# Finishing the first norm in two feature halves, and moving the decay projection behind the first value chunk

**Trace summary.** How to read it: one execution, slowest core, us unless ns; L and a number is a source line. 1 busy time by engine, 2 the same in 40 slices (tenths; PEclk the granted TensorE clock), 3 DMA queues, 4 the chain that set the end, 5 groups by cost and what they waited for, 6 DMA issues and landing times.

```text
span 1356.5 us, 17846 instructions
## 1 busy us (share of the span) xinstructions
PE 1322.9 (98%) x7272; PEld 1113.8 (82%) x7272; DVE 1007.2 (74%) x1193; ACT 691.5 (51%) x907; POOL 80.7 (6%) x144
## 2 busy tenths in 40 slices
PE   6999999999999999999999999999999999999997
PEld 2796888888877888888898778888889977888886
DVE  4998788998897887656874444888887445788886
ACT  3733554444647554444534443656555455656653
POOL 0212101110112100000000000000000000000000
PEclk9999999999999999999999999999999999999999
DMA  9896478886680567554465434455554631445540
GB/s 376 354 351 217 156 287 313 315 313 248 249 325 32 202 249 252 213 186 171 158 212 202 156 125 155 156 190 212 188 186 148 226 125 71 147 164 215 208 158 32
DMA packets 46978, 279.62 MB, mean 206 GB/s; under 512 B 5360, under 2 KB 5744, under 8 KB 19888
## 3 DMA queue, kind: packets, MB, share of 16 engines
q1 hardware_dynamic: 33984, 231.57, 47.0%
q0 software_dynamic: 12912, 46.90, 9.3%
HBM read 277.40 MB, written 1.05 MB: 205 GB/s over the span
## 4 chain that ended last, share of the span: by engine, by line
PE 82%; DVE 11%; DMA 3%; ACT 2%; issue 2%; SPq 0%; POOL 0%; DVEq 0%; ACTq 0%
PE ps L1866 29%; PE ps L2047 18%; PE ps L2045 8%; PE ps L1926 7%; PE ps L1965 5%; DVE w_lo L1110 2%; DVE acc L1120 2%; PE ps L2029 2%; PE ps L2030 2%; PE ps L2031 2%; DMA ada<-in_ada_w 2%; DMA early_a<-in_ada_w 1%; PE ps L2050 1%; PE ps L1948 1%; PE ps L2094 1%
## 5 line engine op out<-in xcount | busy, mean ns | idle before, releaser
L1110 DVE TENSOR_TENSOR w_lo<-raw,w_hi 128x2048 fp32r<-128x2048 f32 x209 | 476.0, 2288 | 136.8 <-ACT w_hi L666 136.1
L666 ACT ACTIVATE w_hi<-raw 128x2048 fp32r<-128x2048 f32 x209 | 397.6, 1910 | 146.9 <-PE ps L1866 96.2
L2047 PE MATMUL ps<-h_both,w_hi 128*128 128x512 f32 x1024 | 358.6, 397 | 0.4 <-issue 0.4
L2045 PE MATMUL ps<-h_both,w_lo 128*128 128x256 f32 x896 | 249.9, 279 | 0.0
L2047 PEld LDWEIGHTS ps<-h_both,w_hi 128*128 128x128 f32 x1024 | 186.6, 188 | 37.6 <-issue 1.2
L2045 PEld LDWEIGHTS ps<-h_both,w_lo 128*128 128x128 f32 x896 | 168.9, 189 | 5.8
L1866 PE MATMUL ps<-w_hi,h_both 128*128 128x512 f32 x592 | 169.0, 392 | 0.0
L1866 PEld LDWEIGHTS ps<-w_hi,h_both 128*128 128x128 f32 x592 | 110.3, 188 | 23.9 <-issue 1.4
L1866 PE MATMUL ps<-w_hi,hid_lo 128*128 128x512 f32 x344 | 107.2, 393 | 0.0
L1866 PE MATMUL ps<-w_hi,hid_hi 128*128 128x512 f32 x344 | 107.0, 392 | 0.0
L1866 PE MATMUL ps<-w_lo,hid_hi 128*128 128x512 f32 x344 | 106.6, 391 | 0.0
(11 more groups left out here) (337 smaller groups left out, 1946.4 us busy)
## 6 DMA issues: line engine op xcount, KB each, us to landing
raw<-in_stream SPq DMA_DIRECT2D x209, 1024.0 KB, 4.9
ada<-in_ada_w POOLq DMA_DIRECT2D x80, 512.0 KB, 6.2
ada<-in_ada_w SPq DMA_DIRECT2D x4, 512.0 KB, 5.4
early_hi<-in_ada_w SPq DMA_DIRECT2D x4, 512.0 KB, 12.2
early_lo<-in_ada_w SPq DMA_DIRECT2D x4, 512.0 KB, 12.2
row<-in_gate_b POOLq DMA_DIRECT2D x4, 512.0 KB, 5.3
x<-in_x SPq DMA_DIRECT2D x1, 1024.0 KB, 8.3
early_a<-in_ada_w SPq DMA_DIRECT2D x2, 512.0 KB, 15.9
```

The source lines that it names most:

```text
L666: act.activation(w_hi[:, s, :], raw[:, s, :], ACT.Copy).then_inc(hi_done[s], 1)
L1110: dve.tensor_tensor(w_lo[:, s, :], raw[:, s, :], w_hi[:, s, :].bitcast(f32), ALU.subtract)\
L2045: pe.matmul(ps[:, bank + f, T:2 * T], wl, h_hi[:, kt, :], start=False, stop=False, skip_group_check=True)
L2047: last = pe.matmul(ps[:, bank + f, :], wh, h_both[:, :, kt, :], start=kt == 0, stop=kt == KT - 1)
```

**Timings so far.**

| what | before |
|---|---|
| median of three runs | 1361.9 us |
| profiled execution, its span | 1358.29 us, 1356.5 us |
| PE busy | 1322.9 us (98%) |
| DVE busy | 1007.2 us (74%) |
| ACT busy | 691.5 us (51%) |
| chain that ended last, by engine | PE 82%, DVE 11%, DMA 3%, ACT 2% |

**Reference program.**

```python
c_act = jax.nn.silu(c)
mod = c_act @ ada_w[0] + ada_b[0]
shift_t, scale_t, ... = split(mod, 6)
h = rmsnorm(x, norm_g[0, 0]) * (1.0 + scale_t) + shift_t
q, k, v, r, a_lr = split(h @ gla_w_in[0], ...)
log_a = log_sigmoid(a_lr @ w_a2 + b_a) / 16          # the decay
b = cumsum(log_a) per chunk of 64 tokens
q_dec = q * 128 ** -0.5 * exp(b);  k_intra = k * exp(-b);  k_state = k * exp(b_last - b)
```

**Change tried.** The shift's eight columns are made in two halves of four, into bank 0 and bank 1, each with its own semaphore and its own addition on VectorE; TensorE starts them once the scale has been read out of bank 1. ScalarE finishes feature pairs 0 and 1 behind the first half, then rounds the second half of chunk 0, then finishes pairs 2 and 3; it also rounds pair 0 itself. VectorE's stream follows the same order, and the low of chunk 1 comes ahead of its wait for the decay's projection. TensorE makes the first value chunk as soon as pair 0 is split, then the decay's projection, then value chunk 1, and then the expansion `z`.

```diff
-            def norm_rows(stage, scale_col, bias_col):
...
+            def first_pair(b):
+                act.wait_ge(tr_done, b + 1)
+                act.wait_ge(*((mod_done, 2) if b >= 2 else (shift_done, 1)))
+                for j in range(2):
+                    kt = 2 * b + j
+                    last = act.activation(h32[:, kt, :], ps[:, 4 + b, j * T:(j + 1) * T], ACT.Identity,
+                                          bias=mod[:, SH_T * KT + kt:SH_T * KT + kt + 1], scale=gsc[:, kt:kt + 1])
+                if b in (0, 3):
+                    ac.inc(last)
+                    act.wait_ge(act_chain, ac.n)
+                    last = act.activation(h_hi[:, 2 * b:2 * b + 2, :], h32[:, 2 * b:2 * b + 2, :], ACT.Copy)
+                last.then_inc(hh_done, 1)
...
             act.activation(w_hi[:, 0, 0:D], raw[:, 0, 0:D], ACT.Copy).then_inc(first_hi, 1)
+            act.wait_ge(gsc_done, 1)
+            first_pair(0)
+            first_pair(1)
             act.wait_ge(raw_in[0], 16)
             act.activation(w_hi[:, 0, D:2 * D], raw[:, 0, D:2 * D], ACT.Copy).then_inc(hi_done[0], 1)
-            act.wait_ge(gsc_done, 1)
-            act.wait_ge(mod_done, 2)
-            norm_rows(TR_N0, ...)
+            first_pair(2)
+            first_pair(3)
...
+            def finish_shift(half):
+                dve.wait_ge(*((ada_mm, 2) if half else (shift_mm, 1)))
+                some = slice(4 * half, 4 * half + 4)
+                last = dve.tensor_tensor(mod[:, some], ps[:, half, some], cols[:, ...], ALU.add)
+                last.then_inc(mod_done if half else shift_done, 1)
...
-            finish_early(SH_T, 0, 2)
+            finish_shift(0)
+            finish_shift(1)
             dve.wait_ge(first_hi, 1)
             dve.tensor_tensor(w_lo[:, 0, 0:D], raw[:, 0, 0:D], w_hi[:, 0, 0:D].bitcast(f32), ALU.subtract)
-            norm_split(TR_N0)
+                .then_inc(first_lo, 1)
+            split_pair(0)
+            split_pair(1)
             dve.wait_ge(hi_done[0], 1)
             dve.tensor_tensor(w_lo[:, 0, D:2 * D], ...).then_inc(lo_done[0], 1)
+            split_pair(2)
+            split_pair(3)
             dve.wait_ge(rope_done, 1)
+            lo(1)
             dve.wait_ge(a_mm, 1)
             dve.tensor_copy(g_a[0:GRANK, :], ps[0:GRANK, 4, 0:T]).then_inc(a_done, 1)
-            for c in range(1, NSLOT):
+            for c in range(2, NSLOT):
                 lo(c)
...
-            pe.wait_ge(ada_half, 1)
-            for j in range(KT):
-                if j == 4:
-                    pe.wait_ge(ada_step, 2 * KT)
-                last = pe.matmul(ps[:, 0, j:j + 1], acc[:, j * P:(j + 1) * P], shp[:, S_ONE:S_ONE + 1], ...)
-            last.then_inc(ada_mm, 1)
+            pe.wait_ge(mod_done, 1)
+            for half, (ready, count) in enumerate(((ada_half, 1), (ada_step, 2 * KT))):
+                pe.wait_ge(ready, count)
+                for j in range(4 * half, 4 * half + 4):
+                    last = pe.matmul(ps[:, half, j:j + 1], acc[:, j * P:(j + 1) * P], shp[:, S_ONE:S_ONE + 1], ...)
+                last.then_inc(ada_mm if half else shift_mm, 1)
+            pe.wait_ge(mod_done, 2)
+            pe.wait_ge(hl_done, 1)
+            for k in range(2):
+                if k:
+                    chunk_ready(0)
+                else:
+                    pe.wait_ge(first_hi, 1)
+                    pe.wait_ge(first_lo, 1)
+                for t in range(TT):
+                    ...  # the 12 matmuls of feature tile k, as in the value chunk before
+            last.then_inc(used[0], 1)
             pe.wait_ge(wal_done, 1)
             ...  # the decay's projection, 24 matmuls
             last.then_inc(a_mm, 1)
-            h_rows(C_GV, 0, 4, lambda b: (mod_done, 2))
+            h_rows(C_GV + 1, 1, 4)
             pe.wait_ge(a_done, 1)
             ...  # z
             last.then_inc(z_mm, 1)
-            for i in range(1, 4):
+            for i in range(2, 4):
                 h_rows(C_GV + i, i, 4)
```

More of the change, by code:

```diff
@@ L272, in build @@
         first_hi = sem("first_hi")
+        first_lo = sem("first_lo")
+        shift_mm = sem("shift_mm")
+        shift_done = sem("shift_done")
         ada_more = [sem(f"ada_more{i}") for i in range(ADA_RING)]
@@ L775, in _ @@
             act.activation(w_hi[:, 0, 0:D], raw[:, 0, 0:D], ACT.Copy).then_inc(first_hi, 1)
+            act.wait_ge(gsc_done, 1)
+            first_pair(0)
+            first_pair(1)
             act.wait_ge(raw_in[0], 16)
             act.activation(w_hi[:, 0, D:2 * D], raw[:, 0, D:2 * D], ACT.Copy).then_inc(hi_done[0], 1)
-            act.wait_ge(gsc_done, 1)
-            act.wait_ge(mod_done, 2)
-            norm_rows(TR_N0, lambda kt: gsc[:, kt:kt + 1], lambda kt: mod[:, SH_T * KT + kt:SH_T * KT + kt + 1])
+            first_pair(2)
+            first_pair(3)
             for c in range(1, NSLOT + 1):
@@ L1173, in scale_tile, with split_pair @@
                 dve.tensor_scalar(xn[:, t, :], x[:, t, :], rstd[:, t:t + 1], None, ALU.mult).then_inc(nd_done, 1)
[L1175 to L1183, removed]
+            def split_pair(b):
+                pair = slice(2 * b, 2 * b + 2)
+                dve.wait_ge(hh_done, b + 1)
+                if b in (1, 2):
+                    link(dve.tensor_copy(h_hi[:, pair, :], h32[:, pair, :]))
+                dve.tensor_tensor(h_lo[:, pair, :], h32[:, pair, :], h_hi[:, pair, :].bitcast(f32), ALU.subtract)\
+                    .then_inc(hl_done, 1)
             def split_tile(stage, t, first, n):
@@ L1263, in finish_early @@
                 dve.wait_ge(mod_done, n)
+            def finish_shift(half):
+                dve.wait_ge(*((ada_mm, 2) if half else (shift_mm, 1)))
+                some = slice(4 * half, 4 * half + 4)
+                last = dve.tensor_tensor(mod[:, some], ps[:, half, some], cols[:, COL_ADAB + 4 * half:COL_ADAB + 4 * half + 4],
+                                         ALU.add)
+                last.then_inc(mod_done if half else shift_done, 1)
             def lambda_products():
@@ L1315, in _ @@
                                      cols[:, COL_NORM:COL_NORM + KT], ALU.add, ALU.mult).then_inc(gsc_done, 1)
-            finish_early(SH_T, 0, 2)
+            finish_shift(0)
+            finish_shift(1)
             dve.wait_ge(first_hi, 1)
-            dve.tensor_tensor(w_lo[:, 0, 0:D], raw[:, 0, 0:D], w_hi[:, 0, 0:D].bitcast(f32), ALU.subtract)
-            norm_split(TR_N0)
+            dve.tensor_tensor(w_lo[:, 0, 0:D], raw[:, 0, 0:D], w_hi[:, 0, 0:D].bitcast(f32), ALU.subtract)\
+                .then_inc(first_lo, 1)
+            split_pair(0)
+            split_pair(1)
             dve.wait_ge(hi_done[0], 1)
@@ L2114, in _ @@
             last.then_inc(ada_mm, 1)
-            pe.wait_ge(ada_half, 1)
-            for j in range(KT):
-                if j == 4:
-                    pe.wait_ge(ada_step, 2 * KT)
-                last = pe.matmul(ps[:, 0, j:j + 1], acc[:, j * P:(j + 1) * P], shp[:, S_ONE:S_ONE + 1],
-                                 start=True, stop=True)
-            last.then_inc(ada_mm, 1)
+            pe.wait_ge(mod_done, 1)
+            for half, (ready, count) in enumerate(((ada_half, 1), (ada_step, 2 * KT))):
+                pe.wait_ge(ready, count)
+                for j in range(4 * half, 4 * half + 4):
+                    last = pe.matmul(ps[:, half, j:j + 1], acc[:, j * P:(j + 1) * P], shp[:, S_ONE:S_ONE + 1],
+                                     start=True, stop=True)
+                last.then_inc(ada_mm if half else shift_mm, 1)
[8 more added lines that the diff above has]
+                for t in range(TT):
+                    high, low = h_hi[:, k, t * P:(t + 1) * P], h_lo[:, k, t * P:(t + 1) * P]
+                    for p in range(3):
+                        for n in range(2):
+                            w = (w_hi, w_lo, w_hi)[p][:, 0, k * D + n * 512:k * D + (n + 1) * 512]
+                            last = pe.matmul(ps[:, 2 * t + n, :], (high, high, low)[p], w, start=k == p == 0, stop=False)
+            last.then_inc(used[0], 1)
             pe.wait_ge(wal_done, 1)
```

**Predicted.** TensorE bounds the whole span, but VectorE the stretch from 47 to about 81 us. The decay starts 5.5 us later, less about 0.9 and perhaps 0.5 us: +4.1 us, so 1366.0 us, range 1362.7 to 1368.3.

**After the run.** New time over old: 1.0036, so close to no change.

The changed kernel takes 1364.47 us (median of 13 runs, 1362.58 to 1369.04), the kernel before 1360.17 us in the same 13 rounds (1357.89 to 1363.39). The ratio is 1.0036, 95% interval 1.0026 to 1.0046: about 4.9 us slower (0.0036 x 1360.17), between 3.5 and 6.3. The profiled execution has a span of 1362.6 us, 6.1 more than the one of before; the two are single executions, so their difference is read for its place and not for its size.

A forecast was written before the change was run, and what follows sets the result against it.

The forecast's parts named there:

- The sum: Whole kernel: decay 5.5 us later, less about 0.9 us idle VectorE time and perhaps 0.5 us given back: +4.1 us.
- TensorE is not the bound where the change acts: From 47 to about 81 us the chain of waits runs on VectorE; delaying the decay there has almost no slack.
- The front gains little, the first real matmul within 0.5 us of where it was: Kernel's front: shift lands about 0.7 us later, halves give about that back; first real matmul moves within 0.5 us.
- Exchanging value chunk 0 and the projection costs TensorE nothing: Behind the first real matmul: value chunk 0 and the decay's projection change places, at no cost to TensorE.
- `z` ends near 52.5 us, so VectorE is 5.5 us late: Value chunk 1, 5.49 us, stands ahead of `z`; the decay's arithmetic and all VectorE work behind it starts 5.5 us later.
- VectorE can't fill the time: Before `z`: lows of chunks 2 and 3, two thirds of 6.67 us, stand behind the projection's copy, ending near 50 us.
- 0.9 us of idle VectorE time and 0.5 us more are given back: Behind `z`: about 0.9 us of idle VectorE time and perhaps 0.5 us before 120 us come off the 5.5 us delay.
- The strongest way to the other side: TensorE, started earlier on the value chunk, keeps its lead while VectorE catches up in later idle time; kernel near 1361 us.

**Why the prediction was right.**

Forecast were 1366.0 us, 4.1 us over the time known then, and a slower kernel with a chance of 0.70. Measured were 1364.47 us and a ratio of 1.0036, about 4.9 us slower. The sum was counted from 1361.9 us, the median of three runs, while the kernel before took 1360.17 us in the runs of the result; that is why the absolute time came out lower than forecast although the cost came out higher. The main cause is the one that the sum rested on: value chunk 1, 5.49 us on TensorE, now stands ahead of `z`, and VectorE, on which (or on transfers that its own steps set off) the chain of waits lies from there to about 118 us, takes up the decay 6.09 us later (53.24 instead of 47.15 us). With that one placement made in the kernel before, and nothing else of the change, the time was 5.2 us over it (ratio 1.0038, 1.0026 to 1.0051), the cost of the whole change.

Point by point:

- *TensorE is not the bound where the change acts.* Right. TensorE, which before had stood 0.29 us for VectorE's second pair of scaled queries, at the second key chunk, now stands 3.35 us for the first pair, at the first key chunk.
- *The front gains little, the first real matmul within 0.5 us of where it was.* The matmul came at 34.53 instead of 35.26 us, 0.73 earlier, just outside; 0.32 of it is the execution's own head start, since VectorE's last step on the shift began at 27.89 instead of 28.21 us in the same trace. For the time the point holds: with the shift and the first norm in halves, and everything behind them in the old order, the ratio was 1.0000 (0.9988 to 1.0012).
- *Exchanging value chunk 0 and the projection costs TensorE nothing.* Right for TensorE, incomplete for VectorE. The projection ends near 45.7 instead of 39.6 us, and VectorE idled 4.43 us for it, which the prediction's sum left out; behind the late `z` it cost nothing more. With `z` put back ahead of value chunk 1 in the changed kernel, 1.8 us over before remained (0.4 to 3.1), its step on `z` at 49.99 us, behind two lows that the late projection holds up. The kernel with the halves alone, which cost nothing, differs from that one only by this exchange and the place of one low. So the exchange is the likely source of the rest, but the intervals of the two (0.4 to 3.1 us, and 1.6 us to either side of nothing) overlap, and it was not run by itself.
- *`z` ends near 52.5 us, so VectorE is 5.5 us late.* `z` ended at 51.21 + 1.93 = 53.14 us, VectorE was 6.09 us late. The 0.6 us more are mostly TensorE's clock, which in this execution rose at about 40.3 instead of 38.4 us (worked out from the rows of the last section): value chunk 0 and the projection together took 11.20 us (34.53 to 45.73) instead of 9.86 (35.26 to 45.12) for the same matmuls, 1.34 us more, of which the earlier start gave 0.73 back.
- *VectorE can't fill the time.* Right. Even with the two lows moved ahead of the wait for the projection, and `z` put back, its step on `z` came only 0.76 us sooner than with `z` put back alone (in two single executions, of 1365.78 and 1358.70 us), and the time did not move (ratio 1.0014 against 1.0013).
- *0.9 us of idle VectorE time and 0.5 us more are given back.* This term was too large. VectorE's lag is 6.09 us at `z`, 5.79 at 115 to 120 us and 5.42 at the entry to the feed-forward part: 0.3 to 0.7 us came back, half of the 1.4 or less. From the step on `z` to the end of the one longer wait for a slab of `ada_w`, VectorE was idle for 2.91 us of 55.48 before and for 2.63 us of 55.19 now. That idle time was mostly not slack: it is a wait for a transfer that VectorE's own step sets off (1.44 us before, 1.35 now) and many small gaps between instructions, and both stay when the whole row of work moves.

The mis-sized terms, 0.6 us too little delay and 0.7 to 1.1 us too much given back, both err toward a smaller loss. They are read from one execution of each kernel, whose spans differ by 6.1 us; the measured 4.9 us stand 0.8 above the forecast of 4.1, which lies inside the interval (3.5 to 6.3 us).

The strongest way to the other side was that TensorE, started earlier on the value chunk, keeps its lead while VectorE catches up. It started 0.73 us earlier and went on without a wait to the end of the queries, near 75.8 us. But the first key chunk goes into a bank that VectorE releases by reading the first query chunk, so the lead ended in the wait of 3.35 us, and VectorE found no idle time in which to catch up.

**What to carry to other kernels.**

Before a piece of work on the busiest engine is moved ahead of another, look at who takes up the result of the one that moves back. Here the totals named TensorE (98% busy), but for 70 us the engine that set the pace was VectorE, and a small product of 1.93 us was its entrance; 5.5 us of useful matmuls put ahead of that entrance cost 5 us. Idle time of an engine is not yet slack: here all but 0.3 us of 2.9 stayed when the engine's work began 6.1 us later, because it lay in small gaps between instructions and in a wait for a transfer that the engine sets off itself.

**What the runs showed of the hardware.**

During TensorE's wait of 3.35 us in the changed kernel its granted clock fell to half. Busy time by stretch of the changed kernel, the granted clock third from the end of each row:

```profile
76.00:77.00 1.00, 0.00 (x0) 0.00 (x0) 1.00 (x2) 1.00 (x1) 0.53 (x1) 1.00 0.79 320
77.00:78.00 1.00, 0.00 (x0) 0.00 (x0) 1.00 (x1) 0.77 (x1) 0.00 (x0) 0.90 1.10 418
78.00:80.00 2.00, 0.89 (x4) 0.89 (x5) 2.00 (x6) 0.00 (x0) 0.00 (x0) 0.50 0.95 365
80.00:82.00 2.00, 2.00 (x11) 2.00 (x11) 2.00 (x2) 0.00 (x0) 0.00 (x0) 0.50 1.04 406
82.00:84.00 2.00, 2.00 (x12) 2.00 (x11) 1.85 (x3) 0.00 (x0) 0.53 (x1) 0.50 1.01 426
84.00:86.00 2.00, 2.00 (x16) 2.00 (x16) 1.97 (x2) 0.00 (x0) 0.00 (x0) 0.84 1.02 424
```

0.50 is the lower of its two levels, 1.2 of 2.4 GHz; a 128x256 matmul shows 0.41 us there and 0.28 at the full clock. Near 85 us, with TensorE at work since 79.11 us, it is back. In this execution it cost nothing: the chain of waits lies on VectorE in this stretch, and VectorE has no bracket there. Where the chain lay on TensorE, the same level cost time: with `z` back and the lows moved, one execution's chunk of 24 matmuls, about half of its time at 0.50, took 7.39 us where the chunk before it took 5.49. The Trainium skill, "TensorE: Matmul & The Clock Gate", section "What's actually happening", describes this as a clock gate that is throttled by default and that activity releases; the trace agrees, with these rows.

The rise in the first layer's first matmuls is not fixed to an instruction. In the changed kernel the granted clock was 0.50 up to 40 us and 0.87 in 40 to 41 us; with `z` put back, a kernel with the same work up to there, it was 0.68 in 38 to 39 us and 1.00 in 40 to 41. In both, value chunk 0 began behind a wait of 2.03 us, at 34.53 and 34.96 us. The rows of the changed kernel, of the one with `z` put back, and of the kernel before:

```profile
40.00:41.00 1.00, 1.00 (x5) 0.77 (x5) 1.00 (x1) 1.00 (x2) 1.00 (x3) 0.87 1.10 438
```

```profile
38.00:39.00 1.00, 1.00 (x4) 0.77 (x3) 0.72 (x2) 1.00 (x1) 0.22 (x1) 0.68 1.08 421
40.00:41.00 1.00, 1.00 (x6) 0.83 (x5) 1.00 (x1) 1.00 (x1) 1.00 (x2) 1.00 1.04 418
```

```profile
38.00:39.00 1.00, 1.00 (x8) 0.75 (x7) 1.00 (x2) 1.00 (x1) 0.91 (x1) 0.80 1.08 422
```

Value chunk 0 took 8.38 us in the chain of the first and 7.44 us in that of the second, 0.94 us from this alone. The same section of the Trainium skill's page says that the number of slow matmuls at a kernel's start varies from run to run; these two traces show such a difference, at a rise that is not the kernel's first (in the changed kernel the granted clock was 1.00 in 28 to 30 us, before it fell). A difference of 1 us near the head of a kernel should not be read from one profile as the work of a change.
